# Experts in an order computed from their counts, and weights in 18 slots of 1 MB in place of 9 of 2 MB

## The diff under test

The ring holds the same 18 MB as 18 slots of 1 MB. Each gate-up piece is now one chunk of 128 features (8 KB in a row in each partition, where it was 16 KB), each down piece is 256 features. TensorE frees and awaits these smaller pieces, and features are laid over the partitions in plain order, so the router's weights, the gains and the transposes lose their stride of two.

Experts 0 and 1 stay first. For the other 30 VectorE ranks the counts on the chip and writes a list: the largest, the 16th, the second, the 17th, and so on, to the 15th and the smallest. SyncE reads each expert's number from the list and computes the address of its weights; VectorE reads it to prepare the one-hot columns, the ranks and the gates of that expert. The list of blocks past 128 rows is made later, in the fourth expert.

```diff
-SLOTS = 9
+SLOTS = 18
-PARTS = 6
-ORDER = [0, 1, 4, 5, 2, 3, 6, 7, 8]
+PARTS = 12
+GU_PARTS = 8
+ORDER = [0, 1, 2, 3, 8, 9, 10, 11, 4, 5, 6, 7, 12, 13, 14, 15, 16, 17]
+FIXED = 2
+FREE = NE - FIXED
...
-                if j < 4:
-                    src = w_gate_up[which, j * 256:(j + 1) * 256, :].rearrange("a (p r) c -> p (a r c)", r=2)
-                    dst = ring[:, ORDER[place], :]
+                if j < GU_PARTS:
+                    src = w_gate_up[which, j * P:(j + 1) * P, :].rearrange("a p c -> p (a c)")
                 else:
-                    src = w_down[which, (j - 4) * 512:(j - 3) * 512, :].rearrange("a (q p r) c -> p (a q) (r c)", q=2, r=2)
-                    dst = part(ring[:, ORDER[place], :], 2, 2 * D)
+                    q = j - GU_PARTS
+                    src = w_down[which, q * 256:(q + 1) * 256, :].rearrange("a (p r) c -> p (a r c)", r=2)
+                dst = half_slot(ORDER[place])
                 sp.dma_start(dst, src).then_inc(landed[place], 16)
...
             for n in range(SLOTS, NE * PARTS):
                 i, j = (n - SLOTS) // PARTS, (n - SLOTS) % PARTS
-                if j < 4:
-                    sp.wait_ge(gu_free, 4 * i + j + 1)
+                if j < GU_PARTS:
+                    sp.wait_ge(gu_free, GU_PARTS * i + j + 1)
                 else:
-                    sp.wait_ge(down_free, 2 * i + j - 3)
-                load(n)
+                    sp.wait_ge(down_free, 4 * i + j - GU_PARTS + 1)
+                if n == FIXED * PARTS:
+                    sp.wait_ge(order_ready, 1)
+                if n >= FIXED * PARTS and n % PARTS == 0:
+                    e = sp.value_load(item_e[0:1, n // PARTS:n // PARTS + 1], min_val=0, max_val=NE - 1)
+                load(n, e if n >= FIXED * PARTS else None)
...
+            def order():
+                free, square = slice(FIXED, NE), ordcmp[:, 0:FREE, 0:FREE]
+                link(nc.vector.tensor_scalar(key[:], counts[:], float(-NE), float(NE * SEQ), ALU.mult, ALU.add))
+                link(nc.vector.tensor_tensor(key[:], key[:], iota[:, 0:NE], ALU.add))
+                link(nc.vector.tensor_tensor(square, across(key[:, free]), along(key[:, free]), ALU.is_lt))
+                link(nc.vector.tensor_reduce(place[:, free], square, AX.X, ALU.add))
+                link(nc.vector.tensor_scalar(upper[:, free], place[:, free], FREE // 2 - 0.5, float(1 - FREE),
+                                             ALU.is_gt, ALU.mult))
+                link(nc.vector.scalar_tensor_tensor(out=place[:, free], in0=place[:, free], scalar=2.0,
+                                                    in1=upper[:, free], op0=ALU.mult, op1=ALU.add))
...
+            def prepare(i):
+                e = dve.value_load(item_e[0:1, i:i + 1], min_val=0, max_val=NE - 1)
+                nc.vector.tensor_copy(esel[i % 4], ident3b[:, bass.ds(e, 1)].to_broadcast([3 * NE, PAIR]))
+                dve.wait_ge(sel_ready, i)
+                nc.vector.tensor_copy(rel[:], rank0[:, bass.ds(e * NT, NT)]).then_inc(sel_step, 1)
+                nc.vector.tensor_copy(info[:, :, 3:6], gate3[:, bass.ds(e * NT, NT), :])
...
+            order()
+            prepare(2)
```

More of the change, by code:

```diff
@@ L25 @@
 PIECE = 4096
-SLOTS = 9
+SLOTS = 18
+HALF = PIECE // 2
 MIX_SLOTS = 4
 MIX_PIECES = 8
-PARTS = 6
-ORDER = [0, 1, 4, 5, 2, 3, 6, 7, 8]
+PARTS = 12
+GU_PARTS = 8
+ORDER = [0, 1, 2, 3, 8, 9, 10, 11, 4, 5, 6, 7, 12, 13, 14, 15, 16, 17]
 EXTRA_MAX = SEQ * TOPK // BLK
@@ L60, in hybrid_layer @@
         negc_rows = nc.dram_tensor("negc_rows", [HEADS, SEQ], F32, kind="Internal").ap()
-        ring = sb("ring", [P, SLOTS, PIECE])
+        ring = sb("ring", [P, SLOTS // 2, PIECE])
         big = sb("big", [P, 12288])
@@ L106, in hybrid_layer @@
         ident3b = big[0:3 * NE, 8992:9008].bitcast(BF16)
-        esel = big[0:3 * NE, 9008:9040].bitcast(BF16)
+        esel = [big[0:3 * NE, 9008 + 32 * j:9040 + 32 * j].bitcast(BF16) for j in range(4)]
+        ordcmp = part(big[:, 6144:7168], NE, NE)
         itemcmp = part(big[:, 9216:9216 + NX * NE], NX, NE)
@@ L165, in hybrid_layer @@
         cxj = sb("cxj", [P, NX])
+        key = sb("key", [P, NE])
+        place = sb("place", [P, NE])
+        upper = sb("upper", [P, NE])
         rel = sb("rel", [P, NT])
@@ L240, in hybrid_layer @@
         items_ready = sem("items_ready")
+        order_ready = sem("order_ready")
         gexp_ready = sem("gexp_ready")
@@ L290, in mix_tile, with half_slot @@
             return part(ring[:, n % MIX_SLOTS, :], *((KD, 512) if n < 6 else (4, D)))
+        def half_slot(slot):
+            return ring[:, slot // 2, slot % 2 * HALF:(slot % 2 + 1) * HALF]
         def gu_tile(slot):
-            return part(ring[:, slot, :], 2, 2 * FF)
+            return half_slot(slot)
         def down_tile(slot):
-            return part(ring[:, slot, :], 2, 2, D)
+            return part(half_slot(slot), 2, D)
         NU = 2 * HEADS * NT
@@ L337, in load_part, with load @@
                 which = slice(e, e + 1) if isinstance(e, int) else bass.ds(e, 1)
-                if j < 4:
-                    src = w_gate_up[which, j * 256:(j + 1) * 256, :].rearrange("a (p r) c -> p (a r c)", r=2)
-                    dst = ring[:, ORDER[place], :]
-                else:
-                    src = w_down[which, (j - 4) * 512:(j - 3) * 512, :].rearrange("a (q p r) c -> p (a q) (r c)", q=2, r=2)
-                    dst = part(ring[:, ORDER[place], :], 2, 2 * D)
+                if j < GU_PARTS:
+                    src = w_gate_up[which, j * P:(j + 1) * P, :].rearrange("a p c -> p (a c)")
+                else:
+                    q = j - GU_PARTS
+                    src = w_down[which, q * 256:(q + 1) * 256, :].rearrange("a (p r) c -> p (a r c)", r=2)
+                dst = half_slot(ORDER[place])
                 sp.dma_start(dst, src).then_inc(landed[place], 16)
-            def load(n):
-                load_part(n // PARTS, n % PARTS, n % SLOTS)
+            def load(n, e=None):
+                load_part(n // PARTS if e is None else e, n % PARTS, n % SLOTS)
             sp.wait_ge(proj_done, 20)
             load(0)
+            load(1)
             sp.wait_ge(proj_done, 24)
-            load(1)
+            load(2)
+            load(3)
             sp.wait_ge(score_done, NU)
@@ L358, in _ @@
                 sp.dma_start(bdown_sb[c * NE:(c + 1) * NE], b_down).then_inc(bdown_in, 16)
-            load(2)
-            load(3)
-            sp.wait_ge(op_done, 2 * NT)
             load(4)
-            sp.wait_ge(op_done, 4 * NT)
             load(5)
             load(6)
+            load(7)
+            sp.wait_ge(op_done, 2 * NT)
+            load(8)
+            load(9)
+            sp.wait_ge(op_done, 4 * NT)
+            load(10)
+            load(11)
+            load(12)
+            load(13)
             sp.wait_ge(gathered, 16)
             sp.wait_ge(h2_out, 16 * NT)
-            load(7)
+            load(14)
+            load(15)
             sp.wait_ge(acc_out, 16 * NT)
@@ L371, in _ @@
             sp.wait_ge(h2_ready, NT)
[L372 removed]
+            load(16)
+            load(17)
             for n in range(SLOTS, NE * PARTS):
                 i, j = (n - SLOTS) // PARTS, (n - SLOTS) % PARTS
[L375 to L379 removed]
+                if j < GU_PARTS:
+                    sp.wait_ge(gu_free, GU_PARTS * i + j + 1)
+                else:
+                    sp.wait_ge(down_free, 4 * i + j - GU_PARTS + 1)
[4 more added lines that the diff above has]
+                load(n, e if n >= FIXED * PARTS else None)
             sp.wait_ge(items_ready, 1)
@@ L386, in _ @@
                     e = sp.value_load(item_e[0:1, bass.ds(i, 1)], min_val=0, max_val=NE - 1)
-                    sp.wait_ge(down_free, i * 2)
+                    sp.wait_ge(down_free, i * 4)
                     for j in range(PARTS):
@@ L506, in _ @@
                 pause(0)
+                if i == 0:
+                    pool.wait_ge(order_ready, 1)
                 if i + 2 < NE:
@@ L662, in _ @@
             act.wait_ge(y_ready, NPAIR)
-            act.dma_start(part(w_r.rearrange("p k c -> p (k c)"), 4, 2 * NE),
-                          w_router.rearrange("(s p r) c -> p s (r c)", p=P, r=2)).then_inc(r_in, 16)
+            act.dma_start(w_r, w_router.rearrange("(k p) c -> p k c", p=P)).then_inc(r_in, 16)
             for t in range(NT):
@@ L718, in _ @@
             for i in range(NE):
+                if i == FIXED:
+                    act.wait_ge(order_ready, 1)
                 more = act.value_load(more_sb[0:1, i:i + 1], min_val=0, max_val=1)
@@ L735, in _ @@
                     act.wait_ge(scattered, i * 16)
-                act.wait_ge(down_free, 2 * i + 2)
+                act.wait_ge(down_free, 4 * i + 4)
                 with act.If(more):
@@ L757, in _ @@
                     act.wait_ge(scattered, i * 16)
-                    act.wait_ge(down_free, i * 2 + 2)
+                    act.wait_ge(down_free, i * 4 + 4)
                     quad_y(0)
```

(112 more changed lines are left out.)

4 lines of the change are left out of this document (1 added, 3 removed).

## The computation

```python
def moe_ffn(h, w_router, b_router, w_gate_up, b_gate_up, w_down, b_down):
    logits = (h @ w_router).astype(jnp.float32) + b_router.astype(jnp.float32)
    top_vals, top_idx = lax.top_k(logits, TOP_K)          # TOP_K = 4 of 32
    gates = jax.nn.softmax(top_vals, axis=-1).astype(h.dtype)
    ...
    def expert_block(args):                               # the rows xb of expert e
        xb, e = args
        gu = xb @ w_gate_up[e] + b_gate_up[e]             # (1024, 2048) each: 8 MB
        gate = jnp.minimum(gu[:, 0::2], SWIGLU_LIMIT)
        up = jnp.clip(gu[:, 1::2], -SWIGLU_LIMIT, SWIGLU_LIMIT)
        act = gate * jax.nn.sigmoid(SWIGLU_ALPHA * gate) * (up + 1.0)
        return act @ w_down[e] + b_down[e]                # (1024, 1024) each: 4 MB
    ...
    out = jax.ops.segment_sum(ys * row_w[:, None], row_tok, num_segments=t + 1)

x = x + moe_ffn(h2, ...)
return rmsnorm(x, final_norm_g)
```

## The kernel as it stood

| what | value |
|---|---|
| median of three runs | 1441.48 us (1440.89 to 1443.23) |
| the profiled execution, its time | 1440.61 us |
| its span | 1438.8 us |
| TensorE busy | 1311.8 us (91%) |
| VectorE, ScalarE, GpSimd busy | 456.1, 261.2, 135.2 us |
| weight pieces of the experts | 128 + 64 of 2048 KB |
| median from issue to landing, gate-up and down | 27.1 and 25.2 us |
| moved in all | 452.63 MB |

### One profiled run, no edit

How to read it: one execution, slowest core, us unless ns; L and a number is a source line. 1 busy time by engine, 2 the same in 40 slices (tenths; PEclk the granted TensorE clock), 3 DMA queues, 4 the chain that set the end, 5 groups by cost and what they waited for, 6 DMA issues and landing times.

```text
span 1438.8 us, 18292 instructions
## 1 busy us (share of the span) xinstructions
PE 1311.8 (91%) x6926; PEld 520.0 (36%) x6926; DVE 456.1 (32%) x1217; ACT 261.2 (18%) x598; POOL 135.2 (9%) x182
## 2 busy tenths in 40 slices
PE   7999998988899999999989998997898988997893
PEld 4445545545233333333323332332232322332231
DVE  2024446536432231323322232321132322321232
ACT  2034444421011110101101011100010100110012
POOL 1000000045010100100101001010000110010000
PEclk9999998999899999999999999999999998998997
DMA  8131111045799999999999999999999999999973
GB/s 294 58 118 59 59 59 59 1 173 215 278 400 398 408 417 380 395 403 401 398 404 404 396 397 393 409 394 404 401 390 402 407 398 377 384 398 400 409 317 124
DMA packets 57271, 452.63 MB, mean 315 GB/s; under 512 B 10088, under 2 KB 10088, under 8 KB 24144
## 3 DMA queue, kind: packets, MB, share of 16 engines
q1 hardware_dynamic: 47360, 424.88, 72.9%
q0 software_dynamic: 6176, 16.79, 4.9%
q10 hardware_dynamic: 3600, 9.07, 1.7%
HBM read 438.24 MB, written 16.79 MB: 316 GB/s over the span
## 4 chain that ended last, share of the span: by engine, by line
PE 70%; DMA 25%; DVE 2%; ACT 1%; issue 1%; POOLq 0%; ACTq 0%; SPq 0%; DVEq 0%
PE bank L1406 23%; DMA ring<-in_w_gate_up_dram 23%; PE bank L1453 9%; PE bank L1430 8%; PE bank L1206 8%; PE bank L1288 4%; PE bank L1203 4%; PE bank L1468 4%; PE bank L1366 2%; PE bank L1226 1%; PE bank L1263 1%; PE bank L1245 1%; PE bank L1396 1%; PE bank L1436 1%; DMA h_rows<-ring 1%
## 5 line engine op out<-in xcount | busy, mean ns | idle before, releaser
L1406 PE MATMUL bank<-ring,big 128*64 128x512 f32 x2048 | 489.9, 623 | 63.3 <-DMA ring<-in_w_gate_up_dram 60.5
L1406 PEld LDWEIGHTS bank<-ring,big 128*64 128x64 f32 x2048 | 146.2, 141 | 342.8 <-issue 249.1
L1453 PE MATMUL bank<-ring,big 128*64 128x512 f32 x1024 | 236.3, 597 | 0.1
L1067 DVE TENSOR_SCALAR big<-bank 128x256 f32<-128x256 f32 x64 | 27.2, 424 | 376.6 <-PE bank L1406 376.6
L1453 PEld LDWEIGHTS bank<-ring,big 128*64 128x64 f32 x1024 | 69.3, 136 | 131.3 <-issue 124.7
L1430 PE MATMUL bank<-ring,big 128*32 128x512 f32 x1024 | 114.8, 601 | 0.0
L1206 PE MATMUL bank<-ring 128*128 128x512 f32 x256 | 112.3, 596 | 0.0
L691 ACT ACTIVATE big<-big 128x256 f32<-128x256 f32 x64 | 26.6, 416 | 367.8 <-DVE big L1067 367.8
L451 POOL TENSOR_TENSOR pausing<-onesrow 1x1 f32<-1x1 f32 x65 | 12.7, 196 | 848.9 <-PE bank L1366 572.0
L1103 DVE TENSOR_SCALAR big<-bank,gate 64x512 f32<-64x512 f32 x32 | 24.1, 752 | 189.8 <-PE bank L1453 189.8
L699 ACT COPY big<-bank 128x256 f32<-128x256 f32 x64 | 24.2, 377 | 283.8 <-PE bank L1436 283.8
(11 more groups left out here) (182 smaller groups left out, 1061.9 us busy)
## 6 DMA issues: line engine op xcount, KB each, us to landing
ring<-in_w_gate_up_dram SPq DMA_DIRECT2D x128, 2048.0 KB, 27.1
ring<-in_w_down_dram SPq DMA_DIRECT2D x64, 2048.0 KB, 25.2
ring<-in_w_in_dram SPq DMA_DIRECT2D x6, 2048.0 KB, 14.1
ring<-in_w_out_dram SPq DMA_DIRECT2D x2, 2048.0 KB, 8.2
ring<-in_x_dram SPq DMA_DIRECT2D x4, 512.0 KB, 5.7
ring<-negc_rows ACTq DMA_DIRECT2D x1, 2048.0 KB, 7.1
h_rows<-ring ACTq DMA_DIRECT2D x4, 512.0 KB, 4.2
acc_rows<-ring ACTq DMA_DIRECT2D x4, 512.0 KB, 10.4
```

The costliest lines, as they stand in the source:

```text
L1406: last = nc.tensor.matmul(sc_bank[p][h * PAIR:(h + 1) * PAIR, :], x[:, k, 0:PAIR], w[:, k % 2, q * 512:(q + 1) * 512], start=False, stop=( ...
L1453: last = nc.tensor.matmul(down_bank[half * PAIR:(half + 1) * PAIR, :], actT[:, q // 2, jj, (q % 2) * PAIR:(q % 2 + 1) * PAIR], w[:, q % 2, ...
```

## Forecast, written ahead of the run

The weight stream bounds the experts; last landing at 1385 us, products ending near 1390 instead of 1414.6, and an unchanged 24 us behind them give 1417 us, 25 less than 1441.5. Range 1407 to 1431 us.

## Measured

Change in run time: -0.39%.

The kernel with the change takes 1437.01 us (median of six, 1434.96 to 1439.26) against 1441.83 us: a ratio of 0.9961, 95% interval 0.9949 to 0.9972. That is faster by 0.4%, about 5 us, where 25 were forecast. The profiled execution took 1438.37 us, with a span of 1436.6 us. It is one of the longer of the six, so its span is only 2.2 us shorter than the one of before.

The account below looks back on a forecast made before the run.

Parts of the forecast that it names:

- The stream is what bounds the experts: Among the experts, 400 to about 1380 us: DMA engines full nearly throughout; TensorE waits 57.8 us for gate-up pieces.
- The last landing is near 1393 us, so TensorE closes 21 us behind the stream: Kernel before, its end: share 0.67 puts last landing near 1393 us; products end at 1414.6, some 21 us later.
- The order takes out the pauses, and the last landing moves up to 1385 us: Weight stream: alternating heavy and light experts keeps the ring from filling; last landing 1393 - 9 - 1 + 2 = 1385 us.
- After the last landing 5 to 7 us are left: End of the experts: about half a down product, 3.58 us, perhaps 5 to 7 us at a lower granted clock.
- a lower clock: TensorE after the last landing: a lower granted clock perhaps stretches the remaining 3.58 us to 5 to 7 us.
- Smaller pieces free room sooner, about 1 us: Weight ring: smaller pieces free room a little sooner, a gain of about 1 us.
- If 8 KB rows stream less well, 33 us are lost: Gate-up stream: 5% on two thirds of 990 us loses 33 us, giving 1450 us; chance of slower by over 0.2%: 0.05.
- The ranking costs 1 to 3 us in the first expert: VectorE in the first expert: ranking the counts delays it by an estimated 1 to 3 us.

Follow-up runs that it names:

- the computed order alone: Kernel before, with nine 2 MB slots and 16 KB rows kept, plus only the change's ranking and expert list: 1436.98 us, ratio 0.9962.

## Review

### Why the prediction was wrong

The direction was right. The time, 1417 us with a range from 1407 to 1431, was not: the kernel measured 1437.0 us. The main cause of the small gain is that the stream of weights, which sets the pace, did not get shorter by any order of the experts that was run; only the work behind its end did, by some 5 us. Between 400 and 1380 us the DMA engines moved 399 GB/s in the kernel before, 399 with the computed order alone and 397 with the full change. The last gate-up weights were complete at 1391.9 us before, 1395.1 with the order alone and 1396.6 with the full change. What the order changed is what TensorE still had to do then. Before, a heavy expert stood second last, TensorE was busy with it until 1392 us, and its products ended 22.8 us behind the last gate-up piece. With two experts near the end of the old kernel changing places, and nothing else, they ended 17.5 us behind it, and the kernel took 1435.1 us, a ratio of 0.9956. With the full change it is 16.6 us, but behind a stream that ends later. Putting a heavy expert back as the second last under the computed order gave 1443.3 us, a ratio of 1.0001 (the kernel before took 1442.8 us beside these two).

- **"The stream is what bounds the experts": right.** With the change TensorE waits 53.2 us for gate-up pieces from 500 us on, where it waited 57.8, and the DMA share, the mean over 16 DMA engines, stays at 1.00 nearly throughout.
- **"The last landing is near 1393 us, so TensorE closes 21 us behind the stream": this step failed first.** The share of 0.67 in the last window is an average over 16 DMA engines, and the kernel waits for a piece until all 16 have marked their part of it. By these marks in the trace the last piece was complete at 1401.6 us, the mean of its 16 marks being 1393.9. TensorE closed 13.0 us behind it, so 8 us of the expected gain were never there. The Trainium skill, "Perfetto Trace Analysis", section "Identifying the Most-Contended Engine", warns that occupancy misleads for DMA because there are 16 engines. The trace agrees: a mean share of 0.67 stood beside a piece that was not complete.
- **"The order takes out the pauses, and the last landing moves up to 1385 us": this step failed as well, and cost most.** The last piece was complete at 1407.5 us, which is 5.9 us later than before, where 8 us sooner was forecast. The pauses between 400 and 1380 us, where the share is under 1.00, add up to 7.4 us before, 7.2 with the computed order alone and 5.2 with the full change; the last two kernels took the same 1437.0 us. In part they moved: with the order alone one stands at 440 us (share 0.95, before 1.02), where the largest expert now is. From the 7th expert's last piece to the 26th's, the mean of the 16 marks took 626.4 us in the kernel before, 626.1 with the order alone and 628.4 with the full change.
- **"After the last landing 5 to 7 us are left": the size was right, the path was not.** It was 5.7 us, but TensorE did not wait for the last down piece. What limits the end is TensorE's own work behind the last gate-up chunk, 16.6 us, during which the down pieces are completed. Nor did a lower clock enter: the granted clock was 1.00 in that stretch.
- **"Smaller pieces free room sooner, about 1 us": no gain in the time.** With the natural order kept on the new slots, the second expert's last piece was complete 3.8 us earlier, but the last of all 2.7 us later, and the kernel took 1443.3 us (ratio 1.0003).
- **"If 8 KB rows stream less well, 33 us are lost": they do by a little at most, and the size was far too large.** Rows of 8 KB alone gave a ratio of 1.0012 (1.0000 to 1.0024), one to two us, and in its trace a last piece complete 4.6 us later.
- **"The ranking costs 1 to 3 us in the first expert": not seen.** With the computed order alone, it was 37.9 us from the start of the first expert's gate-up products to that of the second's, against 37.7 before. The ranking ran on VectorE, from 370.3 to 377.4 us, while TensorE worked on the first expert's products.

The sum in the profiled executions: the last piece complete 5.9 us later, TensorE 7.3 us closer behind it, and 0.7 us less for scatter, read-back and norm (24.1 us before, 23.4 after) make 2.1 us, the difference of the spans but for rounding; the medians differ by 4.8. What is not settled is why the order alone ends the stream later by 4.5 us at the 16th mark and 3.1 us at the mean. In its trace most of that is there by the 7th expert, at 4.0 us in the mean; no run took that stretch by itself. With the heavy expert put back, which leaves the first 28 as they were, the mean is 3.5 us later at the 7th expert too, but only 0.7 us at the end, so part of the difference lies within what single traces differ by.

### What to carry to other kernels

In a kernel bound by a stream, ask of every reordering what it does to the length of the stream. If it moves the same bytes at the same rate, what it can bring is what it takes from the work behind the stream's end, and here a change of places among the last three experts alone brought all of that. Take the end of a stream from the time the last piece is complete, never from an average share of the DMA engines, and count the work from the last piece that TensorE truly waits for. And count recovered pauses only when they are seen to be gone from the sum.

### What the runs showed that was not expected

- The 16 parts of one piece of weights, one for each DMA engine, arrive far apart: the engines mark them one by one. For an expert's last piece in the kernel before, the distance from the first mark to the last grows from 0.4 us in the first expert to 9.6 us in the fifth. It falls back to 1.6 us in the seventh, after a pause of the stream (a share of 0.92 from 540 to 560 us), and is 14.1 us in the twelfth. So the pause goes with the late parts catching up; what spreads them was not tested.
- The last marks straggle: in the later two thirds of the pieces the 16th comes 2.8 us after the 14th in the median, before the change, and 2.9 us with it. The Trainium skill, "DMA: Bandwidth & Descriptors", section "Latency and other measured facts", says that engines 7 and 15 are usually slower than the others in traces, and gives as a best guess a cause tied to SWDGE, the DMAs that software makes descriptors for. The weight pieces came over a hardware queue, and the marks do not say which engines are last, so no run here shows that it is these two.
- Halving the rows from 16 to 8 KB cost 7 ns for every pair of packets (611 against 2 x 309). Halving rows and pieces together, to 8 KB and 1 MB, left the kernel's time unchanged at a ratio of 1.0003.
